# Output projection of a transformer block taken token tile by token tile, norms, transposes and router products of one tile beside the next

### What is the reference?

```python
mixed = (g_attn * (attn @ w_branch_attn[l]) + g_rnn * (rnn @ w_branch_rnn[l])) @ w_out[l]
x = x + gate_m * _rmsnorm(mixed, g_post_mix[l])
h = _rmsnorm(x, g_pre_ffn[l]) * (1 + scale_f) + shift_f
y = _moe(h, w_router[l], b_router[l], w_e1[l], b_e1[l], w_e2[l], b_e2[l])
...
def _moe(h, ...):
    logits = (xf @ w_router + b_router).astype(jnp.float32)
    top_val, top_idx = lax.top_k(logits, TOP_K)
```

### What was edited?

TensorE projects tiles 0 and 1 together, chunk by chunk, then tile 2 over all four chunks, then tile 3 over the first three; it transposes tile 0's `h2`, projects tile 3's last chunk, and takes the other transposes and the logits in a fixed order. All four chunks are given free by tile 3's products. ScalarE and VectorE take the norms in an order that fits. The loads of the biases come first, and each of the four loads, but the residual's own, has a semaphore of its own or is waited for where it is used.

```diff
@@ -1006,10 +1008,10 @@
             round_hi(W_OUT + 3)
 
             act.wait_ge(mrg_done, KT)
+            act.dma_start(btab[:, :], a["b_e1"][0]).then_inc(bt_in, 16)
             act.dma_start(x2[:, :, :], x_tok).then_inc(xe_in, 16)
-            act.dma_start(btab[:, :], a["b_e1"][0]).then_inc(bt_in, 16)
-            act.dma_start(wr[:, :, :], a["w_router"][0].rearrange("(k p) n -> p k n", p=P)).then_inc(bt_in, 16)
-            act.dma_start(brt[:, :], a["b_router"].to_broadcast([P, NE])).then_inc(bt_in, 16)
+            act.dma_start(wr[:, :, :], a["w_router"][0].rearrange("(k p) n -> p k n", p=P)).then_inc(wr_in, 16)
+            act.dma_start(brt[:, :], a["b_router"].to_broadcast([P, NE])).then_inc(brt_in, 16)
 
             act.wait_ge(bpart_done, 1)
             squares = [0]
@@ -1045,15 +1047,17 @@
 
             post_norm(0)
             post_norm(1)
-            for i in range(TT):
-                pre_norm(i)
-                if i + 2 < TT:
-                    post_norm(i + 2)
-                if i == TT - 1:
-                    act.dma_start(x2_d.rearrange("(i p) d -> p i d", p=P), x2[:, :, :]).then_inc(x2_out, 16)
-                if i:
-                    h2_columns(i - 1)
-            h2_columns(TT - 1)
+            pre_norm(0)
+            pre_norm(1)
+            post_norm(2)
+            pre_norm(2)
+            h2_columns(0)
+            post_norm(3)
+            h2_columns(1)
+            pre_norm(3)
+            act.dma_start(x2_d.rearrange("(i p) d -> p i d", p=P), x2[:, :, :]).then_inc(x2_out, 16)
+            h2_columns(2)
+            h2_columns(3)
 
             zero = [i for i in range(M1) if i not in NATIVE_UP]
 
@@ -1491,7 +1495,7 @@
             advance(W_MIX - 1)
 
 
-            dve.wait_ge(bt_in, 48)
+            dve.wait_ge(bt_in, 16)
             for part in range(3):
                 link(v.tensor_copy(bt16[:, :], btab[:, :]))
                 link(v.tensor_copy(bpart[NE * part:NE * part + NE, :], bt16[:, :]))
@@ -1537,6 +1541,8 @@
 
             def choose(i):
 
+                if i == 0:
+                    dve.wait_ge(brt_in, 16)
                 dve.wait_ge(lg_ps, i + 1)
                 link(v.tensor_tensor(lg[:, i, :], ps[:, 2 * i, 0:NE], brt[:, :], ALU.add))
                 link(v.max(top8[:, i, :], lg[:, i, :]))
@@ -1544,14 +1550,16 @@
 
             residual(0)
             residual(1)
-            for i in range(TT):
-                modulate(i)
-                if i + 2 < TT:
-                    residual(i + 2)
-                if i == TT - 2:
-                    choose(0)
-            for i in range(1, TT):
-                choose(i)
+            modulate(0)
+            modulate(1)
+            residual(2)
+            modulate(2)
+            residual(3)
+            choose(0)
+            modulate(3)
+            choose(1)
+            choose(2)
+            choose(3)
 
             link(v.tensor_copy(idxf[:, :, :], idx8[:, :, :]))
             for k in range(TOPK):
@@ -1999,38 +2007,55 @@
                 last.then_inc(chunk_used if t % 2 else ap_ps, 1)
 
 
-            for q in range(4):
-                parts = chunk(W_OUT + q)
-                pe.wait_ge(mrg_done, 2 * q + 2)
-                if q == 0:
-                    pe.wait_ge(mrg_sum, KT)
-                for i in range(TT):
-                    for h in range(2):
-                        for kk in range(2):
-                            for s_, (xa, wa) in enumerate(PARTS):
-                                wk = parts[wa].rearrange("p (k n) -> p k n", k=2)
-                                last = mm(ps[:, 2 * i + h, :], mrgT[xa][:, 2 * q + kk, i * P:(i + 1) * P], wk[:, kk, h * 512:(h + 1) * 512],
-                                          start=q == 0 and kk == 0 and s_ == 0, stop=q == 3 and kk == 1 and s_ == 2,
-                                          skip_group_check=True)
-                    if q == 3 and i < TT - 1:
-                        last.then_inc(op_ps, 1)
-                last.then_inc(chunk_used, 1)
-
+            def project_out(i, q):
+                w = W_OUT + q
+                hi_w, lo_w = hi[hi_slot(w)][:, :], lo[WEIGHTS[w] % RS][:, :]
+                for h in range(2):
+                    for kk in range(2):
+                        for s_, (xa, wa) in enumerate(PARTS):
+                            wk = (hi_w, lo_w)[wa].rearrange("p (k n) -> p k n", k=2)
+                            last = mm(ps[:, 2 * i + h, :], mrgT[xa][:, 2 * q + kk, i * P:(i + 1) * P], wk[:, kk, h * 512:(h + 1) * 512],
+                                      start=q == 0 and kk == 0 and s_ == 0, stop=q == 3 and kk == 1 and s_ == 2,
+                                      skip_group_check=True)
+                if i == TT - 1:
+                    last.then_inc(chunk_used, 1)
+                elif q == 3:
+                    last.then_inc(op_ps, 1)
+
+            def turn_h2(i):
+                pe.wait_ge(h2_done, i + 1)
+                for k in range(KT):
+                    last = nc.tensor.transpose(ps[:, 2 * i + k // 4, (k % 4) * P:(k % 4 + 1) * P], h2[i % 3][:, k * P:(k + 1) * P], ident[:, :])
+                last.then_inc(h2_tr, 1)
 
             def logits(i):
+                if i == 0:
+                    pe.wait_ge(wr_in, 16)
                 pe.wait_ge(hfT_done, i + 1)
                 for k in range(KT):
                     last = mm(ps[:, 2 * i, 0:NE], hfT[i % 2][:, k, :], wr[:, k, :], start=k == 0, stop=k == KT - 1)
                 last.then_inc(lg_ps, 1)
 
-            for i in range(TT):
-                pe.wait_ge(h2_done, i + 1)
-                for k in range(KT):
-                    last = nc.tensor.transpose(ps[:, 2 * i + k // 4, (k % 4) * P:(k % 4 + 1) * P], h2[i % 3][:, k * P:(k + 1) * P], ident[:, :])
-                last.then_inc(h2_tr, 1)
-                if i:
-                    logits(i - 1)
-            logits(TT - 1)
+            for q in range(4):
+                pe.wait_ge(split_done, W_OUT + q + 1)
+                pe.wait_ge(mrg_done, 2 * q + 2)
+                if q == 0:
+                    pe.wait_ge(mrg_sum, KT)
+                project_out(0, q)
+                project_out(1, q)
+            for q in range(4):
+                project_out(2, q)
+            for q in range(3):
+                project_out(3, q)
+            turn_h2(0)
+            project_out(3, 3)
+            turn_h2(1)
+            logits(0)
+            turn_h2(2)
+            logits(1)
+            logits(2)
+            turn_h2(3)
+            logits(3)
 
             pe.wait_ge(mask_done, 1)
             mm(ps[:, 0, 0:(TT + 1) * NE], ahead16[:, :], mask16[:, :, :].rearrange("p i e -> p (i e)"), start=True, stop=False, skip_group_check=True)
```

More of the change, by code:

```diff
@@ L502, in hybrid_block @@
         bt_in = sem("bt_in")
+        wr_in = sem("wr_in")
+        brt_in = sem("brt_in")
         bpart_done = sem("bpart_done")
```

### Where does the old version spend its time?

How to read it: one execution, slowest core, us unless ns; L and a number is a source line. 1 busy time by engine, 2 the same in 40 slices (tenths; PEclk the granted TensorE clock), 3 DMA queues, 4 the chain that set the end, 5 groups by cost and what they waited for, 6 DMA issues and landing times.

```text
span 1847.7 us, 20960 instructions
## 1 busy us (share of the span) xinstructions
PE 1662.7 (90%) x6926; PEld 1229.6 (67%) x6926; DVE 1382.8 (75%) x1197; ACT 1048.9 (57%) x1037; POOL 298.3 (16%) x281
## 2 busy tenths in 40 slices
PE   1799999988899469999999999999999999999871
PEld 1677678876577446767777767777767777777640
DVE  5678754766545757898898898889889889888626
ACT  2246831456622324677677677668667767766511
POOL 0400000100000010321323223132132222312100
PEclk9899999999999579999999999999999999999985
DMA  8434136221125557999999999999999999999535
GB/s 317 134 137 134 42 133 217 85 87 51 46 84 221 206 207 293 395 416 389 391 420 392 381 413 394 384 402 402 378 388 415 381 377 413 385 376 400 194 144 230
DMA packets 113856, 519.83 MB, mean 281 GB/s; under 512 B 17554, under 2 KB 50674, under 8 KB 59506
## 3 DMA queue, kind: packets, MB, share of 16 engines
q1 hardware_dynamic: 98970, 491.34, 67.9%
q0 software_dynamic: 9568, 17.23, 2.7%
q10 hardware_dynamic: 5272, 10.67, 1.6%
HBM read 514.46 MB, written 19.66 MB: 289 GB/s over the span
## 4 chain that ended last, share of the span: by engine, by line
PE 62%; DVE 16%; issue 9%; ACT 8%; DMA 3%; SPq 1%; POOL 0%; DVEq 0%; POOLq 0%; ACTq 0%
PE ps L2080 28%; PE ps L2096 13%; PE ps L1812 9%; DVE lo L1664 7%; PE ps L1997 2%; PE ps L2012 2%; PE ps L2052 2%; ACT hi L1082 2%; ACT hi L850 1%; PE ps L2067 1%; DMA xt<-x_dram 1%; PE ps L1879 1%; PE ps L1926 1%; PE ps L2060 1%; DVE gmin L1697 1%
## 5 line engine op out<-in xcount | busy, mean ns | idle before, releaser
L1664 DVE TENSOR_TENSOR lo<-raw,hi 128x2048 fp32r<-128x2048 f32 x318 | 716.8, 2286 | 156.3 <-ACT hi L1082 156.3
L1082 ACT ACTIVATE hi<-raw 128x2048 fp32r<-128x2048 f32 x318 | 596.8, 1911 | 231.1 <-PE ps L2080 216.9
L1812 PE MATMUL ps<-hT,hi 128*128 128x512 f32 x720 | 237.5, 404 | 16.7 <-DVE qbd L1423 8.2
L2080 PE MATMUL ps<-hi,x_a 128*128 128x512 f32 x864 | 242.6, 410 | 0.0
L2080 PEld LDWEIGHTS ps<-hi,x_a 128*128 128x128 f32 x864 | 162.3, 191 | 41.8 <-issue 9.4
L747 POOL TENSOR_TENSOR ticks<-eps 128x1 f32<-128x1 f32 x100 | 69.2, 692 | 744.7 <-ACT ysb L1119 721.9
L1812 PEld LDWEIGHTS ps<-hT,hi 128*128 128x128 f32 x720 | 136.8, 190 | 54.4 <-issue 15.7
L1812 PE MATMUL ps<-hT,lo 128*128 128x512 f32 x360 | 141.4, 393 | 0.0
L2080 PE MATMUL ps<-hi,x_b 128*128 128x512 f32 x480 | 137.0, 407 | 4.0 <-DVE lo L1664 2.8
L2096 PE MATMUL ps<-raw,a 128*128 128x512 f32 x288 | 129.4, 592 | 0.0
L2080 PE MATMUL ps<-raw,x 128*128 128x512 f32 x288 | 129.4, 592 | 0.0
(11 more groups left out here) (326 smaller groups left out, 2486.4 us busy)
## 6 DMA issues: line engine op xcount, KB each, us to landing
raw<-w_e_dram SPq DMA_DIRECT2D x396, 1024.0 KB, 8.8
raw<-w_ada_dram SPq DMA_DIRECT2D x24, 1024.0 KB, 6.9
raw<-w_in_dram SPq DMA_DIRECT2D x15, 1024.0 KB, 5.7
raw<-w_merge_gate_dram SPq DMA_DIRECT2D x8, 1024.0 KB, 5.2
yk<-yk_d SPq DMA_DIRECT2D x4, 2048.0 KB, 14.4
raw<-w_branch_rnn_dram SPq DMA_DIRECT2D x8, 640.0 KB, 4.4
raw<-w_branch_attn_dram SPq DMA_DIRECT2D x4, 1024.0 KB, 4.8
raw<-w_out_dram SPq DMA_DIRECT2D x4, 1024.0 KB, 4.8
```

The lines of the kernel that those rows point to most:

```text
L1082: s.activation(hi[u.slot(i)][:, :], raw[i][:, :], ACT.Copy).then_inc(hi_done, 1)
L1664: v.tensor_tensor(lo[i][:, :], raw[i][:, :], hi[u.slot(i)][:, :].bitcast(F32), ALU.subtract).then_inc(split_done, 1)
L1812: last = mm(ps[:, bank, :], wk[:, k, c0:c0 + P], acts[xa][:, k0 + k, :], start=start and k == 0 and q == 0, stop=stop and k == kn - 1 and ...
L2080: last = mm(ps[:, q, :], x_, w[:, q * 512:(q + 1) * 512], start=False, stop=i == M1 - 1, skip_group_check=True)
```

### What were the times without the change?

| | |
|---|---|
| median of 3 runs | 1852.51 us (1850.18 to 1853.71) |
| profiled execution, its own time | 1849.45 us |
| its span | 1847.7 us |
| busy TensorE, VectorE, ScalarE | 90%, 75%, 57% of the span |
| share of the chain that ended last: TensorE, VectorE, ScalarE | 62%, 16%, 8% |
| of which the output projection (L2012) | 2% |

### Did it help?

New time over old: 0.9967, so close to no change.

| | before | after |
|---|---|---|
| median of 7 runs each | 1850.18 us | 1843.74 us |
| ratio of the times, 95% interval | | 0.9967 (0.9956 to 0.9977) |
| profiled execution: span | 1847.7 us | 1841.5 us |
| first projection matmul | 552.6 us | 554.0 us |
| last h2 written by VectorE, behind that matmul | 60.9 us | 53.3 us |

The kernel is faster by 6.4 us. In the two profiled executions the stretch that the change acts on, from the first projection matmul to the end of the last logits, is 9.3 us shorter; 1.4 us are lost ahead of it and 1.7 behind it, which leaves the 6.2 us by which the spans differ.

The account below looks back on a forecast made before the run. A chain of projection, norms, last transposes and logits sets the end: projection to 597.4 us, norms 8.5, then turn, copy and logits to 611.7 instead of 623.7. Saving 12 us gives 1840.5 us, range 1836.5 to 1846.5.

Parts of the forecast that it names:

- the gain: From projection to last logits: last logits end at 611.7 us instead of 623.7, saving 12 us; chance of faster 0.87.
- both waits of the first norm had to go: Norms under the projection: tile 0 summed at about 572 us, bias work starting near 561 instead of 574.2.
- the length of the chain up to the last h2: Projection ends at 597.4 us, about 1 us later, with one turn inside; then one tile's norms, 8.5 us.
- the term for the last turn, the copy, the last logits and the hand-overs: Behind the last norms: turn 1 to 2 us, copy about 1.1, one tile's logits, hand-overs up to 1.5.
- a middle between the two clocks: TensorE's last turn and logits: turn 1 to 2 us; logits 3.3 at half clock, 1.7 at full.
- The way to end slower: First expert's 8 MB weights meet 4 MB writes, 30 us until about 620; splits stall, about 1857 us; slower 0.05.

### Why was the prediction right in direction and size of the time, and too high on the gain?

**The main cause.** The kernel went from 1850.18 to 1843.74 us because the norms of token tiles 0 to 2, on VectorE and ScalarE, now run under the output projection. VectorE wrote the last tile's h2 (the input of the router and the experts) 60.9 us behind the first projection matmul before the change and 53.3 us after it. These 7.6 us are most of the 9.3 by which the stretch from the first projection matmul to the last logits became shorter in the profile (71.1 to 61.8 us). The other 1.7 lie behind the last h2. The logits of one tile, and no longer of two, stand behind the last turn (the transposes of that h2 on TensorE): 3.63 us instead of 6.68. In return ScalarE's last copy, which the logits of the tile before had covered, stands open with 1.1 us, and the turn ends 0.2 us later behind h2. The clock is no part of this difference, as the granted clock was 0.50 for the last turn and the last logits in both kernels. With the clock kept at 1.00 by matmuls of no use, the old order took 65.4 us for the stretch, and the new order and loads, with one copy moved as well, 57.7: 7.7 us less. In the times the old order so filled (0.9974 of before, 0.9965 to 0.9983) cannot be told from the changed kernel (0.9967, 0.9956 to 0.9977); that the two gain by different things is read from the traces, where the last h2 of the filled kernel stays at 60.8 us.

**Right: both waits of the first norm had to go.** The prediction counted on the bias work starting early as well as on the new order of the matmuls. With the new order and the old loads the kernel took 1851.06 us, 0.9992 of before; with the new loads and the old order 0.9997. The first norm waited for the later of two things, the bias work and the first tile's sums. In the kernel before they ended within 2.7 us of each other (585.6 and 588.3 us), so the new order alone could bring the first norm only that much forward and the new loads alone not at all. With the order alone even this was lost again: TensorE stood 3.35 us inside the projection for tile 0's h2, and the last h2 came 63.2 us behind the first matmul.

**Right: the length of the chain up to the last h2.** The projection with one tile's transposes inside was forecast at 44.8 us and took 44.7; the last tile's norms were forecast at 8.5 and took 8.6 (598.7 to 607.3). The first norm came 22.1 us behind the first matmul instead of the forecast 19.4, as the biases landed only 7.5 us after their issue, in a time when the DMA engines were full (a share of 1.01 from 557 to 565 us). That cost nothing: VectorE stood idle for 3.45 us before it took up tile 3.

**Wrong: what follows the last h2.** The step that failed is the term for the last turn, the copy, the last logits and the hand-overs, put at 5.8 us. It took 8.5. Two things were mis-sized. First, TensorE takes its matmuls in program order, and tile 2's logits stand ahead of tile 3's turn. They waited 2.54 us for a copy that ScalarE does only after tile 3's second norm, so the turn began at 609.1, 1.8 us after its h2. (The Trainium skill, "PSUM — Partial Sum Buffer", section "Engine vs sequencer instructions", says that matmuls start and complete in program order. The trace agrees: the turn stood ready for 1.8 us and did not pass the logits.) With that copy moved ahead of the norm the turn began when h2 was there, and the stretch fell from 61.8 to 60.2 us. Second, the clock fell to 0.50 behind that wait, so the turn and the logits took 1.95 and 3.62 us; the prediction had taken a middle between the two clocks. (The Trainium skill, "TensorE: Matmul & The Clock Gate", section "HAM oscillation — how this bites in real kernels", tells of a kernel whose clock falls back in each wait for a transfer, of about 3 to 5 us, between bursts of matmuls. The trace agrees that the clock falls behind a wait, but here behind a shorter one, of 2.54 us for a copy: 1.00 before the wait at 603.9 us, 0.50 from 609.) Moving the copy did not keep the clock: it fell in the 1.81 us for which TensorE then waited for h2. With the copy moved and the wait filled they took 1.09 and 1.97, the stretch was 57.7 us, and the kernel took 0.9938 of before, 1838.5 us, where 1840.5 was forecast for the kernel without these two edits. So the two terms, with hand-overs shorter than had been allowed for, make the 2.7 us by which the stretch came out longer than forecast. The gain fell short by 5.6 us (12 forecast, 6.4 measured); the rest is not explained. That the time itself missed by only 3.2 us is in part luck: the kernel before came out 2.3 us lower in seven runs (1850.18) than in the three that the forecast started from (1852.51).

**The way to end slower did not come.** The prediction named the late release of the four weight slots: loads of the first expert's weights would meet the writes of h2 and of the residual sum (x2) and stall the splits. The DMA engines were indeed full from 596 to 624 us, but the first expert's splits ran from 612.0 back to back. The collision showed itself elsewhere, where the loads were put back in the changed kernel: there VectorE waited 3.2 us for the write of tile 0's h2 before it could reuse its buffer.

**Left open.** The stretch is 9.3 us shorter in the profile, the medians 6.4 us. Ahead of the projection the code is the same in all eight profiled kernels, and its first matmul came anywhere from 548.9 to 554.1 us; from the last logits to the end they took 1224.0 to 1226.7 us. Each is one execution, and the seven times of the kernel before alone lie 7.1 us apart. Whether about 1 us is really given back in the expert stage was not settled: the two longest of these last pieces (1226.6 and 1226.7 us) belong to the two kernels with the copy moved, but the changed kernel's 1225.7 is also that of the new order with the old loads and of the old order with the clock kept at 1.00.

### What carries over to other kernels?

When an instruction waits for two things that end at nearly the same time, look for the second before pricing the removal of the first: here the loads alone and the order alone gave nothing, and both together 6.4 us. Once a stage is moved under another, price the last item's chain hop by hop, with the order of every in-order engine on it: a copy that stood behind the wrong norm held the last transposes back by 1.8 us. Moving it gave 1.6 us of the stretch, and filling the wait that was left, so that the clock stayed up, another 2.5. Read how much of a stretch lies behind the last input of the slower engine, since a faster TensorE can only shorten that part.

### What was not expected of the hardware?

TensorE's granted clock fell behind waits shorter than the 3 us seen in the kernel before: behind 2.54 us and, in another run, 1.81 us. Filling the waits of the old order with transposes of 128 columns kept it at 1.00 for three tiles, and it fell at about 614 us, though no wait of TensorE since the projection had been longer than 0.73 us; filled with matmuls of 512 columns it stayed at 1.00 to the end. What makes the difference was not tried further.
